# A two-layer hybrid backbone step: first norms inside the mixer's first slots, adaLN weights loaded as float32, and a new order at the feed-forward seams

**Trace summary.** One profiled execution on the slowest core, in us unless ns is written; L12 is line 12 of the kernel. 1 busy time (PEld: TensorE's weight loads), 2 busy tenths in 40 slices (PEclk: granted clock), 3 DMA queues, 4 the chain that ended last, 5 costly groups with the idle time before them and its releaser, 6 DMA issues.

```text
span 3069.7 us, 46242 instructions; the slowest of 8 cores (3045.7 to 3069.7 us)
## 1 busy us (share of the span) xinstructions
PE 2461.8 (80%) x14712; PEld 1229.5 (40%) x14712; DVE 1365.5 (44%) x2614; ACT 1308.8 (43%) x2132; POOL 794.8 (26%) x885
## 2 busy tenths in 40 slices
PE   1378787777676989899995777877777698989997
PEld 0145344443333434344443433444333243434443
DVE  1366766667531223232216767576653132313221
ACT  3654657466441323232327365756553131312221
POOL 0154756556410000000004466555541000000000
PEclk9899889887788999999997988899778799999998
DMA  7474565654334555646533333243122546565553
GB/s 168 94 114 81 100 113 97 109 91 94 88 95 141 170 184 157 191 153 194 169 108 80 73 72 84 50 91 65 48 92 80 175 152 191 153 195 159 171 167 108
DMA packets 132283, 377.45 MB, mean 123 GB/s; under 512 B 11728, under 2 KB 34512, under 8 KB 130128
## 3 DMA queue, kind: packets, MB, share of 16 engines
q1 hardware_dynamic: 111168, 291.65, 30.5%
q0 software_dynamic: 20880, 82.85, 17.1%
HBM read 421.64 MB, written 74.45 MB: 162 GB/s over the span
## 4 chain that ended last, share of the span: by engine, by line
PE 64%; ACT 10%; DVE 9%; DMA 7%; issue 7%; POOL 1%; SPq 1%; DVEq 0%; ACTq 0%; POOLq 0%
PE pj L680 52%; DVE u_s L1413 3%; PE pj L711 3%; DMA rh_s<-w_up_b 2%; PE pA L694 2%; DMA rr_s<-xT 2%; ACT L1186 1%; PE pA L790 1%; PE pA L784 1%; ACT rh_s L1186 1%; ACT hT_s L1026 1%; DVE tn_s L1365 1%; DMA rh_s<-w_out_b 1%; ACT L1206 1%; PE pO L825 1%
## 5 line engine op out<-in xcount | busy, mean ns | idle before, releaser
L680 PE MATMUL pj<-hT_s,rh_s 128*128 128x512 bf16 x3520 | 782.4, 385 | 64.4 <-DMA rh_s<-w_up_b 37.8
L680 PEld LDWEIGHTS pj<-hT_s,rh_s 128*128 128x128 bf16 x3520 | 348.1, 99 | 495.6 <-issue 93.5
L1661 DVE TENSOR_TENSOR rh_s<-pj,u_s 128x512 bf16<-128x512 f32 x220 | 152.1, 691 | 633.2 <-PE pj L680 563.4
L680 PE MATMUL pj<-rh_s 128*128 128x512 bf16 x1760 | 399.5, 384 | 1.9 <-DVE rh_s L1661 1.9
L1298 ACT ACTIVATE u_s<-pj 128x512 f32<-128x512 f32 x220 | 130.7, 594 | 512.4 <-PE pj L680 512.2
L680 PEld LDWEIGHTS pj<-rh_s 128*128 128x128 bf16 x1760 | 173.0, 99 | 214.5 <-issue 25.1
L1413 DVE SCALAR_TENSOR_TENSOR u_s<-u_s,g_s,pP 128x128 f32<-128x128 f32 x624 | 216.1, 346 | 93.1 <-PE pP L752 29.7
L680 PE MATMUL pj<-hT_s,gw_s 128*128 128x512 bf16 x640 | 220.4, 507 | 32.2 <-ACT rsh_s L1206 17.7
L680 PE MATMUL pj<-hT_s,hw_s 128*128 128x512 bf16 x960 | 232.2, 395 | 6.7 <-DVE sgg_s L1525 3.9
L1585 DVE SCALAR_TENSOR_TENSOR rr_s<-pj,small_s,rr_s 128x512 f32<-128x512 f32 x96 | 72.0, 750 | 270.4 <-PE pj L680 270.4
L680 PE MATMUL pj<-ro_s,rh_s 128*128 128x512 bf16 x640 | 153.0, 388 | 48.4 <-DMA rh_s<-w_out_b 48.4
(11 more groups left out here) (164 smaller groups left out, 3653.4 us busy)
## 6 DMA issues: line engine op xcount, KB each, us to landing
rh_s<-w_up_b SPq DMA_DIRECT2D x220, 512.0 KB, 4.0
rh_s<-w_down_b SPq DMA_DIRECT2D x80, 704.0 KB, 4.3
w_up_b<-w_up POOLq DMA_DIRECT2D x44, 512.0 KB, 7.9
tn_s<-ada_w POOLq DMA_DIRECT2D x40, 512.0 KB, 6.0
rh_s<-w_out_b SPq DMA_DIRECT2D x40, 512.0 KB, 5.1
rr_s<-xT SPq DMA_DIRECT2D x8, 2048.0 KB, 11.1
ro_s<-rope SPq DMA_DIRECT2D x32, 512.0 KB, 5.4
w_down_b<-w_down POOLq DMA_DIRECT2D x16, 704.0 KB, 7.4
```

The costliest lines, as they stand in the source:

```text
L680: i = pe.matmul(po[:, :], lhsT=w[:, kc, :], rhs=src[:, kc, :], start=(kc == 0), stop=(kc == nk - 1))
L1661: ve.tensor_tensor(out=act[:, j, :], in0=pu[:, :], in1=gate[j % 2], op=ALU.mult).then_inc(s["pj_dve"], 1)
```

**Old kernel.**

- time, median of 3 runs: 3238.28 us (3065.01 to 3367.9)
- time of the profiled execution: 3070.71 us
- its span, slowest core (core 7): 3069.7 us
- TensorE busy: 2461.8 us (80%)
- VectorE, ScalarE, GpSimd busy: 44%, 43%, 26%
- chain that ended last: TensorE 64%, ScalarE 10%, VectorE 9%, DMA 7%, issue 7%
- granted TensorE clock, core 7: 0.909 of full speed

**Reference program.**

```python
def layer(x, cond, s0_h, s0_r, pos, p):
    mod = jax.nn.silu(cond.astype(jnp.float32)) @ p["ada_w"] + p["ada_b"]
    mod = mod.reshape(cond.shape[:-1] + (6, D_MODEL))
    sh_m, sc_m, g_m, sh_f, sc_f, g_f = [mod[..., i, :][..., None, :] for i in range(6)]
    h = rmsnorm(x, p["norm_mix"]) * (1.0 + sc_m) + sh_m
    y, S_a, S_b = token_mixers(h, p, s0_h, s0_r, pos)   # HGRN2 heads and retention heads, both directions
    x = x + g_m * y
    h = rmsnorm(x, p["norm_ffn"]) * (1.0 + sc_f) + sh_f
    gate, up = jnp.split(h @ p["w_up"], 2, axis=-1)
    x = x + g_f * ((jax.nn.silu(gate) * up) @ p["w_down"])
    return x, S_a, S_b
```

**Modification.**

- At the start, SyncE's queue loads the first block of x and then the 16 first adaLN tiles as float32 in five parts, into the buffers of hT and of RH; ScalarE casts the even tiles and VectorE the odd ones. GpSimd's casting loads of the first mixer weights wait for the second part.
- Only block 0 (in the order of work) is squared ahead of slot 0. The norms of blocks 0 and 1 are applied before slot 0, and that of block t + 1 before slot t; the squares of block t + 2 come behind slot t. Half of these squares are made on VectorE. The later adaLN tiles move from slots 0 to 39 to slots 5 to 44.
- At the seam, `norm2` comes ahead of slot 45, the up projections are cut into more pieces around slots 45 to 47, and the head norm of the items of slots 45 and 46 is finished between these pieces. The loads of the second o_cat block come at slot 45, the second residual block at slot 47 and the third later; ring loads run up to four ahead, and between the store and the load of a residual block five more ring loads are issued.
- The last norm ahead of layer 1 is split over its slots 0 and 1, and the decay tables of layer 1 are made in the `dn` of block 0. The last store of the result goes out in two halves.

```diff
--- before.py
+++ after.py
...
+ADA_SLOT = 5
+
+ADA_PARTS = ((0, 4), (4, 8), (8, 10), (10, 12), (12, 16))
...
-    if l != 0 or t >= 40:
+    if l != 0 or not ADA_SLOT <= t < ADA_SLOT + 40:
         return []
-    return [(0, 16 + i) if i < 32 else (1, i - 32) for i in (2 * t, 2 * t + 1)]
+    n = 2 * (t - ADA_SLOT)
+    return [(0, 16 + i) if i < 32 else (1, i - 32) for i in (n, n + 1)]
...
     for t in range(44):
+        if l == 0 and t == 0:
+            steps.append(("n1", 0))
+        if l == 0 and t < NBLK - 1:
+            steps.append(("n1", t + 1))
         steps.append(("slot", t))
-        if l == 1 and t == 0:
-            steps.append(("last_norm", 0))
-    steps += [("slot", 44), ("out", 0), ("slot", 45), ("norm2", 0), ("up", 0, 0, 11), ("slot", 46),
-              ("up", 0, 11, NFF), ("slot", 47)]
+        if l == 0 and t < NBLK - 2:
+            steps.append(("sq1", t + 2))
+        if l == 1 and t < 2:
+            steps.append(("last_norm", 0, 4 * t, 4 * t + 4))
+    steps += [("slot", 44), ("out", 0), ("norm2", 0), ("slot", 45), ("up", 0, 0, 2), ("sum", 45), ("up", 0, 2, 4),
+              ("slot", 46), ("up", 0, 4, 6), ("sum", 46), ("up", 0, 6, 8), ("slot", 47), ("up", 0, 8, NFF)]
...
+def vector_square(key, kc):
+
+    return key[0] == "n1" and kc % 2 == 1
...
+        adt = [hT[:, :, :].rearrange("p k t -> p (k t)").bitcast(F32).rearrange("p (j c) -> p j c", c=1024),
+               RH[:, 16384:28672].bitcast(F32).rearrange("p (j c) -> p j c", c=1024)]
+        adw = [adt[0][:, j, :] if j < 10 else adt[1][:, j - 10, :] for j in range(16)]
         sqn = [KT[2][:, :, :].rearrange("p a b -> p (a b)"), sb("sqn_s", [128, TB], BF16)[:, :]]
+
+        sqn1 = [sqh[:, :], sqn[1], och[:, :], KT[3][:, :, :].rearrange("p a b -> p (a b)")]
...
             pw.wait_ge(setup_dve, 11)
-            pw.wait_ge(ada_first, 16)
+            for kc in range(KC):
+                square_sum(("n1", 0, 0), kc)
             for j in range(16):
+                pw.wait_ge(ada_cast if j % 2 == 0 else ada_castd, j // 2 + 1)
                 ada(0, j, adf[:, j, :, :])
-            for i in range(NBLK):
-                for kc in range(KC):
-                    square_sum(("n1", 0, i), kc)
             for l in range(L):
                 for st in layer_steps(l):
                     if st[0] == "slot":
                         slot(l, st[1])
+                    elif st == ("n1", 0):
+                        for kc in range(KC):
+                            square_sum(("n1", 0, 1), kc)
+                    elif st[0] == "sq1":
+                        for kc in range(KC):
+                            square_sum(("n1", 0, st[1]), kc)
...
-            decay_tables(0)
-            for i in range(NBLK):
-                key = ("n1", 0, i)
-                for kc in range(KC):
-                    square(key, kc)
-                root(key)
-                for kc in range(KC):
-                    shift(key, kc)
+            decay_tables(0, range(H))
+            def squares_of(i):
+
+                for kc in range(0, KC, 2):
+                    square(("n1", 0, i), kc)
+
+            squares_of(0)
+            for j in range(0, 16, 2):
+                aw.wait_ge(ada_first[ada_part(j)], 16)
+                ac.activation(out=adf[:, j, :, :].rearrange("p k c -> p (k c)"), in_=adw[j], func=AF.Copy).then_inc(ada_cast, 1)
             for l in range(L):
                 for st in layer_steps(l):
                     if st[0] == "slot":
                         slot(l, st[1])
+                    elif st[0] == "n1":
+                        i = st[1]
+                        root(("n1", 0, i))
+                        for kc in range(KC):
+                            shift(("n1", 0, i), kc)
+                        if i == 0:
+                            squares_of(1)
+                    elif st[0] == "sq1":
+                        squares_of(st[1])
                     elif st[0] == "out":
                         for f in range(KC):
                             square(("n2", l, st[1]), f)
+                    elif st[0] == "sum":
+                        head_root(l, st[1], late=True)
                     elif st[0] == "norm2":
                         root(("n2", l, st[1]))
+                        keys_out(l, 45, 3)
...
+                            if i == 0 and l + 1 < L and f < H:
+                                decay_tables(l + 1, (f,))
...
+            for kc in range(1, KC, 2):
+                vector_squares(("n1", 0, 0), kc)
+            decay_masks(0, range(H))
+            for j in range(1, 16, 2):
+                vw.wait_ge(ada_first[ada_part(j)], 16)
+                ve.tensor_copy(out=adf[:, j, :, :].rearrange("p k c -> p (k c)"), in_=adw[j]).then_inc(ada_castd, 1)
+                if j >= 3:
+                    ada(0, j - 3)
+                    ada(0, j - 2)
+            ada(0, 14)
+            ada(0, 15)
             vw.wait_ge(cst_in, 16)
-            for j in range(16):
-                ada(0, j)
-            for i in range(NBLK):
-                for kc in range(KC):
-                    normed(("n1", 0, i), kc)
-            decay_masks(0)
-            vw.wait_ge(s["nrs"], C("nrs", ("n1", 0, NBLK - 1)))
-            zero_banks(0)
             for l in range(L):
                 for st in layer_steps(l):
                     if st[0] == "slot":
+                        if st[1] == 5:
+                            zero_banks(l)
                         slot(l, st[1])
+                    elif st[0] == "n1":
+                        i = st[1]
+                        for kc in range(KC):
+                            normed(("n1", 0, i), kc)
+                        if i == 0:
+                            for kc in range(1, KC, 2):
+                                vector_squares(("n1", 0, 1), kc)
+                    elif st[0] == "sq1":
+                        for kc in range(1, KC, 2):
+                            vector_squares(("n1", 0, st[1]), kc)
...
+                        end(l, 45)
...
+                            if i == 0 and l + 1 < L and f >= KC - H:
+                                decay_masks(l + 1, (f - KC + H,))
                     elif st[0] == "last_norm":
-                        for kc in range(KC):
+                        for kc in range(st[2], st[3]):
                             normed(("nn", st[1], NBLK - 1), kc)
-                        if st[1] + 1 < L:
-                            decay_masks(st[1] + 1)
-                            zero_banks(st[1] + 1)
...
             def first_casts():
-                po.dma_start(out=adf, in_=adaw_d[0, :, 0:16, :].rearrange("p t (k c) -> p t k c", c=128)).then_inc(ada_first, 16)
+
+                gw_.wait_ge(ada_first[1], 16)
...
+                parts = 2 if l == L - 1 and i == NBLK - 1 else 1
+                for part in range(parts):
+                    k0, k1 = part * KC // parts, (part + 1) * KC // parts
+                    sw.wait_ge(s["nt"], C("nt", (("nn", l, i), k1 - 1)))
+                    sp.dma_start(out=dst[:, k0:k1, b * TB:(b + 1) * TB],
+                                 in_=xbuf[n][:, k0:k1, :]).then_inc(s["x_out%d" % n], 16)
...
-                load_x(-1, i)
+            load_x(-1, 0)
+            for i, (j0, j1) in enumerate(ADA_PARTS):
+                dst = adt[0][:, j0:j1, :] if j0 < 10 else adt[1][:, j0 - 10:j1 - 10, :]
+                sp.dma_start(out=dst, in_=adaw_d[0, :, j0:j1, :]).then_inc(ada_first[i], 16)
+            load_x(-1, 1)
             ahead = 0
             for l in range(L):
                 for st in layer_steps(l):
-                    if st[0] == "slot":
+                    if st[0] == "n1" and st[1] + 2 < NBLK:
+                        load_x(-1, st[1] + 2)
...
                             load_x(l, 1)
-                            load_x(l, 2)
-                            load_oc(l, 1)
+                            if l + 1 < L:
+
+                                sw.wait_ge(s["R3"], C("R3", (l, NITEM - 1)))
+                                sw.wait_ge(s["so3"], C("so3", (l, NITEM - 5 + ORDER2[l].index(0))))
+                                sp.dma_start(out=tab, in_=tab_d).then_inc(tab_in, 16)
                     elif st[0] == "out":
                         ahead += 4
-                        loads_up_to(ahead)
+                        loads_up_to(ahead + 4 if st[1] == 0 else ahead)
                     elif st[0] == "up":
                         i, j0, j1 = st[1:]
                         if i > 0 and i + 1 < NBLK:
                             load_oc(l, i + 1)
                         ahead += j1 - j0
-                        loads_up_to(ahead - 8)
                         if i > 0:
+                            loads_up_to(ahead - 8)
                             store_x(l, i - 1)
+                            loads_up_to(ahead - 3)
                             if i + 2 < NBLK:
                                 load_x(l, i + 2)
-                        loads_up_to(ahead)
```

(52 more changed lines are left out.)

139 lines of the change are left out of this document (80 added, 59 removed).

**Predicted.** TensorE, 80% busy in its span, was taken to bound the kernel; 34 + 40 + 14 + 15 + 15 + 3 = 121 us, less 25 us, made 96 us off 3070.71 us: 2975 us, range 2900 to 3120.

**Effect.** Change in run time: -5.0%.

The changed kernel takes 0.9503 of the time of the kernel before (95% interval 0.9482 to 0.9524): about 2915 us (2912.91 to 2921.26) against about 3067 us. Some runs of both kernels, up to 3240 and 3368 us, had one die or both at a lower clock; they are left out here, while the plain medians, 3041.29 and 3075.71 us, mix both kinds. The forecast 2975 us was 96 us down; measured are some 152 us down.

A forecast was written before the change was run, and what follows sets the result against it.

The forecast's parts named there:

- TensorE bounds the kernel: Whole kernel: TensorE is 80% busy in its span, so nearly all time removed where it stands idle counts.
- The start: Before slot 0: first projection near 75 us, 69 us earlier; norm work in the first slots gives back 35, keeping 34.
- The seams: Mixer to feed-forward: earlier ring loads remove about 40 us of output-weight waits, slot 45 behind the norm about 14.
- The up projections: Feed-forward up projections: five ring loads between stores and loads of residual blocks take 15 us off 37.8 us of waits.
- The step to layer 1: Layer 1's slot 1: the 21.5 us wait behind the last norm and the decay tables loses 15 us.
- A denser TensorE and contending loads: Deduction of 25 us: a denser TensorE may be granted less clock, and loads at the start contend.
- The end: End of the kernel: the halved last store brings 3 us.

**Why the change made the kernel faster, and where the prediction was right and wrong.**

The main cause is the order of the transfers on SyncE's queue together with the order of computing around it. At the two seams from mixer to feed-forward, which gave 57.6 of the 152 us, TensorE had waited 25.0 and 23.5 us for the output weights of block 1. In the up projections, which gave 38.1 us, it had waited 8 to 9 us twice in each layer. In both places the loads of the weights stood in the queue behind a transfer that waited for something else. With the one line undone that puts ring loads between the store and the load of a residual block, the kernel took 2955 us and not 2915 us (0.9644 of the time before, 0.9601 to 0.9686, where the changed kernel has 0.9503), and the up projections in its trace gave back 37.9 of the 38.1 us. With only the seam's loads put back it took 2982 us (0.9731, 0.9702 to 0.9760), and with only the seam's computing put back 2955 us (0.9630, 0.9570 to 0.9689).

That a waiting transfer holds all behind it is shown by the queue's own waits. At the seam of layer 0 it stood 71.1 us on VectorE's last head outputs before, 97.6 us with the old loads put back into the changed kernel, and 29.9 us in the changed kernel; in the up projections it stood 9.6 us on the landing of the store of a residual block (7.6 us with the line undone) and not at all after. The Trainium skill, "DMA: Bandwidth & Descriptors", section "Anatomy of one DMA — SWDGE (gpsimd) path", says that a semaphore wait happens on the issuing sequencer before the transfer is dispatched. It says so of GpSimd's path; these waits of SyncE's queue, 71.1 and 9.6 us, agree.

**TensorE bounds the kernel, and what is removed at its idle places counts: right.** TensorE's busy time changed by 16.5 us, the time by 152 us.

**The start, 69 us earlier and 35 us given back, 34 us kept: right in its sum, wrong in its parts.** The lead is 36.3 us in the early slots and 31.2 us later. But slot 0's first projection had been at 118.12 us and not at 143.94 us; the latter was slot 1's, read from a chain of waits that leaves short pieces out. It moved to 64.50 us (75 us were expected), by 53.6 us, and the early slots gave back only 17 us of that. And the norms between the slots, which were to carry it, brought nothing: with all five norms ahead of slot 0 again the kernel took 2916 us (0.9518, 0.9491 to 0.9545). They cost the slots what they had cost ahead of them: with the norms in front slot 0 began 33.3 us later, and the early slots took 31.6 us less. So the 35 us of norm work in the slots was sized well; what the forecast lacked is that the same slots lost 14 us otherwise (158.5 us without norms against 172.8 us before, where the wait of 19.0 us for adaLN tiles lay in them). Of the 36.3 us, 21.4 us are seen in the trace of the kernel with the norms in front, whose norms ended at 105.7 us and not at 127.2 us: the first norm began 10.7 us earlier, and one took 12.0 us and not 15, with squares on two engines, four buffers for them and scaling in place. That this pace comes from these three was read from the trace and not tried alone. With the casting load of the first adaLN tiles put back the kernel took some 7 us more (0.9527, 0.9500 to 0.9555), within the overlap of the intervals, and in its trace the first down projection of layer 0 came 8.4 us later. The wait for the first pair of later adaLN tiles, 19.0 us before, is gone; with a wait of 8.5 us put back only 3 us were left some slots later, so its share stays open.

**The seams, 40 + 14 = 54 us: right in size.** They gave 26.3 and 31.3 us. The prediction added two independent gains, though, 40 us for the loads and 14 us for the norm ahead of slot 45, and they are not independent. Old loads with new computing cost 30 us in the seam of layer 0 and 37 us in that of layer 1 by the traces, more than the seams had gained; old computing with new loads cost 20 and some 15 us. So against the kernel before, by these differences, the new computing alone would bring nothing or less, the new loads alone some 23 us, and both 57.6 us. The link is that the queue's program follows the steps of the computing: the second residual block is loaded behind slot 47, and when slot 47 comes late its load does too (with the old computing TensorE waited 10.5 us for that block in layer 0).

**The up projections, 15 us: the mechanism was right, the size wrong.** It was 38.1 us. The total of the waits in the profile was 37.8 us, and the prediction took off less than half of it without giving a reason. The five ring loads hid all of the store's landing (9.6 us), and the clock gave 2.1 to 2.3 us more for each stretch.

**The step to layer 1, 15 us: right in size,** 11.9 us by the traces; this part was not tried alone.

**A denser TensorE and contending loads cost 25 us: wrong, and the step that failed.** With the idle time gone the granted clock rose over the whole span of the slowest core, from 0.909 to 0.917. In the stretches between two first `dn` it went from 0.96 to 1.00, and the same 609 matmuls took 131.7 us and not 133.8 us; with the ring order undone it fell back to 0.96 and 133.3 us. The waits of 8 to 9 us had been followed by slower matmuls: the 152 behind such a wait took 35.2 us, where 152 without one took 33.0 us, as the lower of the two levels (1.2 and 2.4 GHz) was granted for a part of them. Behind the wait of 8.7 us that ended at 1118.97 us (kernel before) the granted clock, the third number from the right, was

```profile
1114.00:1119.00 5.00, 0.03 (x1) 0.07 (x2) 0.00 (x0) 0.00 (x0) 0.00 (x0) 0.50 1.00 363
1119.00:1123.00 4.00, 4.00 (x10) 1.43 (x11) 0.00 (x0) 0.31 (x1) 0.00 (x0) 0.50 0.66 269
...
1127.00:1131.00 4.00, 4.00 (x20) 1.85 (x19) 0.69 (x1) 0.89 (x2) 0.00 (x0) 1.00 0.56 175
```

The Trainium skill, "TensorE: Matmul & The Clock Gate", section "Part 1: The HAM clock gate", states that the throttled state is the default and that activity releases it; the trace agrees, with 0.50 at the end of the wait and in the first matmuls behind it, and 1.00 from 1127 us on. The same section states a peak-current limiter that takes a whole die to 13/16 of the clock (0.81) once three of its cores run dense matmuls. In the dense stretches of the changed kernel no such thing is seen: 1.00 on all eight cores. A level of 0.81 does occur here, but on two cores of a die at a time: on cores 4 and 5 in the first slots of the kernel before and on cores 6 and 7 at its end.

A part of the feared loss did come: in the slots of layer 0 the granted clock fell from 0.88 to 0.89 before to 0.87 on all eight cores, and the stretch took 5.1 us more (400.0 to 405.1 us). That is a fifth of the 25 us, and its cause stays open. How far contending loads at the start cost time was not tried; the last of the first adaLN tiles had landed by 47.8 us, where 55 us were reckoned. Without the deduction of 25 us and with 38 for 15 in the up projections the sum would have been 144 us.

**The end, 3 us: short by 7 us, which the change did not make.** Behind the last scaling 7.35 us became 4.38 us, the 3 us of the halved store. The other 7 us are the last eight `dn` groups. In the kernel before (chain of waits, start us, us, what) its slowest core, core 7, ran them at a granted clock of 0.81:

```profile
3015.99 5.78 PE pj L680 x22
...
3022.03 5.78 PE pj L680 x22
```

and the changed kernel at the full one:

```profile
2873.21 4.75 PE pj L744 x22
...
2878.17 4.75 PE pj L744 x22
```

Cores 3 and 4 of the kernel before were at 1.00 from 3012 to 3046 us, and only cores 6 and 7 at 0.81, so these 7 us are a matter of two cores in that one execution and no gain of the change.

**What to carry to other kernels.**

Where loads, stores and prefetches share one in-order queue, list for each what it waits for, and put those with free buffers ahead of the one that waits for a landing or for the last result: here that and the matching order of steps were worth 96 of 152 us. Look at the queue's own waits, not only at TensorE's. Moving work from the front into later slots that the same engines bound gained nothing by itself here; what the trace shows as gained is that the work was made faster (12.0 us for a norm and not 15). An idle gap of 8 to 9 us removed from TensorE paid twice here, by the gap and by 2.1 to 2.3 us for the clock behind it.

**What the runs showed of the hardware that was not expected.**

- In the feed-forward part the granted clock was higher the denser TensorE worked: 1.00 in stretches whose waits for up weights were 1.4 us at most (changed kernel), 0.96 to 0.98 where one was 8 to 9 us (kernel before, and the changed one with the ring order undone). In the slots this did not hold: 0.87 after and 0.88 to 0.89 before, with TensorE busy 79% and 78% of the stretch.
- A granted clock of 0.81 came on two cores of a die while the other two were not held to it: cores 6 and 7 for the last dense stretch of the kernel before (22 matmuls in 5.78 us and not 4.75 us), and again cores 6 and 7 in the slots of layer 0 with the seam's computing put back (0.81 from 492 to 519 us, the other six cores 0.92 to 0.94), where it cost core 7 some 11 us.
- One casting load of 8 MB of float32 on GpSimd's queue delayed the small loads that SyncE's queue issued beside it: 261 KB of constants landed after 39.0 us and not after 5.9 us (39.3 us in the kernel before, which has the same casting load), a block of x after 51.0 us and not 12.0 us (medians of three and four). The uncast loads of the same bytes, issued behind them in the same queue as the constants, did not.
